# Own-token products with raw weights as the stationary operand, in plain fp32, in the place of split weights that stream

## Chip, cores and metric

One Trainium2 chip, a program on all 8 of its cores. Each core computes everything that its own 64 output tokens need and talks to no other core. The time is device microseconds of the slowest core, the median of several executions.

## What is computed

The reference is a trunk of two layers over 528 tokens of 1024 channels (16 meta tokens ahead of 512), in fp32. Each layer is a half-step SwiGLU net, a token mixer, and a second half-step net; a last norm follows.

```python
def swiglu(h, w_in, w_out):
    u = h @ w_in
    gate, up = u[..., :D_FF], u[..., D_FF:]
    return (jax.nn.silu(gate) * up) @ w_out
...
    for layer in range(DEPTH):
        h = h + 0.5 * swiglu(rms_norm(h, g_ffn1[layer]), w_ffn1_in[layer], w_ffn1_out[layer])
        u = rms_norm(h, g_mix[layer])
        if layer % 2 == 0:
            h = h + attn_mixer(u, w_attn_in[i], b_forget[i], w_attn_out[i])
        else:
            h = h + pool_mixer(u, w_pool[i], pool_scale[i])
        h = h + 0.5 * swiglu(rms_norm(h, g_ffn2[layer]), w_ffn2_in[layer], w_ffn2_out[layer])
    return rms_norm(h, g_final)[:, N_META:]
```

D_FF is 2816. The attention mixer has 8 stick-breaking and 8 forgetting heads of 64 channels, taken in 8 pairs; the pooling mixer subtracts each token from trailing means over 2, 4, 8 and 16 tokens and maps each of 4 channel groups with a 256x256 matrix.

## The kernel before, in words

A core needs the first net, the keys and the values for all 528 tokens (T). Queries, the output projection, and every later stage are needed only for its own 64 tokens and a halo of 16, 80 in all (Q); the last net for 64 (OWN). These are the own-token stages.

**Weights** come as a stream of 300 units, each 128 partitions x 1024 columns of fp32, 512 KB (8 of them 384 KB): 68 of the first net, 8 each of keys (K_AT), queries (Q_AT), values (V_AT) and output projection (O_AT), 66 for each of the three own-token nets, and 2 for pooling. SyncE fetches them in order (`fetch`, L360) into raw places: 13 of `raw`, 8 of `more_raw` (free when the last value product is done), 9 of `kv_raw` (freed pair by pair as keys and values are used up). The table `SLOT` is made ahead of time from the order in which places come free; SyncE waits for a place in the order of the units.

**Splitting.** A unit that is used in fp32r is first split into a high and a low part: ScalarE copies it to `w_hi` (L814), VectorE subtracts (L1054) to `w_lo`, in a ring of 4. A product is then three passes (high x high, high x low, low x high).

**All-token products** (`in_step`, L404; L459 for the outgoing half of the first net) hold a 128x128 block of weights still and stream 264 tokens at a time, twice. The change leaves them as they are.

**Own-token products** hold the tokens still (128 channels x 80 tokens) and stream 512 columns of weights, in fp32r: queries at L498, the first three units of the output projection at L603, the nets of layer 0 and 1 at L654 (`chunk_in`, gate and up of 256 hidden channels) and L678 (`chunk_out`). Each unit takes six passes of 512 columns. The rest of the projection (L603, `raw,o_all`), pooling (L722) and the last net (L759, L780) stream raw weights in plain fp32; the last net puts two 64-token halves beside each other in the array. A plain fp32 product is issued as two loads and two passes in the trace, where the program has one matmul. Results have the tokens on partitions, so hidden activations and the stream are turned by TensorE (L635, L664, L734, L770), and pooling is a product with a band matrix (L711: 80 tokens x 128 channels held still in plain fp32, 64 columns streamed, then L722).

**Order on TensorE** is written out by hand. For pair i: the value product of the unit, inside it at step 5 the weighing of pair i-2 (L579), then `pair_scores(i)` (L549, L555), the turning of the values (L523) and of the probabilities of pair i-1 (L565). The next value product waits until VectorE has copied the turned values out (L1186). ScalarE makes the exponentials, VectorE the masks, maxima and scans. Between two own-token stages VectorE adds the product to the stream (L1264) before anything of the next stage can start.

## Time and profile before

| | |
|---|---|
| median of 3 runs | 870.89 us (869.45 to 871.53) |
| the profiled execution, its own time | 861.02 us |
| its span, core 1, the slowest | 859.2 us (854.9 to 859.2 over the cores) |
| TensorE matmul / weight load busy | 95% / 78% |
| VectorE / ScalarE busy | 55% / 42% |
| moved by DMA | 160.90 MB, mean 187 GB/s |

The profile is of one execution on the slowest core. Times in its rows are microseconds from the start of the span (us) or nanoseconds (ns); L404 is line 404 of the kernel. PE is the matmul, PEld the weight load of TensorE, which the trace records apart; DVE is VectorE, ACT ScalarE, SP SyncE. A matmul's recorded duration has its pipeline latency in it, so the pace of a stream of them is read from start to start. The granted clock of TensorE is given as a share of 2.4 GHz: 1.00 is 2.4 GHz, 0.50 is 1.2 GHz.

### The profile page before, as it was taken

What the parts mean: (1) busy time and instruction counts of PE and PEld (TensorE: products, weight loads), DVE (VectorE), ACT (ScalarE), POOL (GpSimd) and SP (SyncE); (2) the same over time, 40 slices, a digit from 0 to 9 for tenths busy, and PEclk for the clock granted to TensorE, in tenths of its full rate; (3) what the DMA queues carried; (4) which work ended last, traced back from release to release, by engine and by line L of the source; (5) the groups of instructions that cost most, each with busy time, mean ns of one, the idle gap of its engine ahead of it and who ended that gap; (6) DMA issues with size and microseconds to landing.
All of it is one profiled execution on the core that took longest, in us unless ns stands there. A gap on an engine that the chain in (4) does not pass through costs nothing.

```text
span 859.2 us, 13386 instructions; the slowest of 8 cores (854.9 to 859.2 us)
## 1 busy us (share of the span) xinstructions
PE 816.3 (95%) x5669; PEld 672.5 (78%) x5669; DVE 470.4 (55%) x571; ACT 360.0 (42%) x495; POOL 4.1 (0%) x12
## 2 busy tenths in 40 slices
PE   5999999999999999999999999999999999999765
PEld 4999999999999999999998888756665666642111
DVE  4754442344443344466536666759998999930001
ACT  5532221222221122244325444568888988821001
POOL 0000000000000000000000000000000000000000
PEclk9999999999999999999999999999999999999998
DMA  8943233233233213234136233699999999999995
GB/s 262 331 135 89 84 98 99 74 98 96 77 99 92 73 58 98 80 119 121 52 98 197 74 99 103 184 335 330 333 334 327 322 330 337 328 340 322 342 323 194
DMA packets 45306, 160.90 MB, mean 187 GB/s; under 512 B 5288, under 2 KB 5544, under 8 KB 45248
## 3 DMA queue, kind: packets, MB, share of 16 engines
q1 hardware_dynamic: 44800, 159.35, 58.0%
q8 instruction: 45, 0.74, 0.4%
q0 software_dynamic: 288, 0.57, 0.3%
q14 instruction: 13, 0.11, 0.0%
q10 hardware_dynamic: 160, 0.13, 0.0%
HBM read 159.77 MB, written 0.26 MB: 186 GB/s over the span
## 4 chain that ended last, share of the span: by engine, by line
PE 85%; DMA 10%; DVE 3%; ACT 1%; issue 1%; SPq 0%; DVEq 0%
PE pair L404 41%; PE pair L459 15%; PE pair L654 14%; PE pair L678 7%; DMA kv_raw<-weights 4%; DMA raw<-weights 3%; DMA more_raw<-weights 2%; PE pair L603 2%; PE pair L498 1%; PE pair L549 1%; PE pair L759 1%; PE pair L579 1%; PE pair L479 1%; PE pair L555 1%; DVE stats L1204 1%
## 5 line engine op out<-in xcount | busy, mean ns | idle before, releaser
L1054 DVE TENSOR_TENSOR w_lo<-raw,w_hi 128x1024 fp32r<-128x1024 f32 (+1 forms) x154 | 185.8, 1210 | 64.7 <-ACT w_hi L814 61.9
L404 PE MATMUL pair<-x_hi,w_hi 128*128 128x264 f32 x960 | 199.9, 289 | 14.7 <-DVE w_lo L1054 10.2
L814 ACT ACTIVATE w_hi<-raw 128x1024 fp32r<-128x1024 f32 (+1 forms) x154 | 160.5, 1043 | 105.4 <-PE pair L459 72.4
L404 PE MATMUL pair<-x_lo,w_hi 128*128 128x264 f32 x960 | 196.8, 287 | 0.0
L404 PE MATMUL pair<-x_hi,w_lo 128*128 128x264 f32 x960 | 195.8, 285 | 0.0
L404 PEld LDWEIGHTS pair<-x_hi,w_hi 128*128 128x128 f32 x960 | 150.3, 191 | 17.2 <-DVE w_lo L1054 11.6
L404 PEld LDWEIGHTS pair<-x_lo,w_hi 128*128 128x128 f32 x960 | 151.0, 190 | 0.0
L404 PEld LDWEIGHTS pair<-x_hi,w_lo 128*128 128x128 f32 x960 | 151.0, 191 | 0.0
L459 PE MATMUL pair<-hid_hi,w_hi 128*128 128x264 f32 x352 | 71.7, 285 | 0.0
L459 PE MATMUL pair<-hid_lo,w_hi 128*128 128x264 f32 x352 | 71.5, 285 | 0.0
L459 PE MATMUL pair<-hid_hi,w_lo 128*128 128x264 f32 x352 | 71.1, 283 | 0.0
L858 ACT ACTIVATE hid_hi<-hid_s 128x528 fp32r<-128x528 f32 x22 | 14.2, 646 | 103.7 <-DVE hid_s L1112 103.7
L654 PE MATMUL pair<-w_hi,px_hi 128*80 128x512 f32 x176 | 55.8, 398 | 1.7 <-DVE w_lo L1054 0.6
L459 PEld LDWEIGHTS pair<-hid_hi,w_lo 128*128 128x128 f32 x352 | 54.7, 189 | 0.0
L654 PE MATMUL pair<-w_lo,px_hi 128*80 128x512 f32 x176 | 54.7, 392 | 0.0
L459 PEld LDWEIGHTS pair<-hid_lo,w_hi 128*128 128x128 f32 x352 | 54.6, 188 | 0.0
L654 PE MATMUL pair<-w_hi,px_lo 128*80 128x512 f32 x176 | 54.4, 390 | 0.0
L459 PEld LDWEIGHTS pair<-hid_hi,w_hi 128*128 128x128 f32 x352 | 54.4, 189 | 0.0
L1054 DVE TENSOR_TENSOR w_lo<-kv_raw,w_hi 128x1024 fp32r<-128x1024 f32 x41 | 49.8, 1223 | 7.1 <-ACT w_hi L814 5.8
L1120 DVE SCALAR_TENSOR_TENSOR h<-pair,h 128x528 f32<-128x528 f32 x24 | 17.0, 708 | 53.9 <-PE pair L459 53.5
L855 ACT ACTIVATE silu_s<-gate_s 128x528 f32<-128x528 f32 x22 | 14.2, 647 | 75.3 <-DVE gate_s L1103 75.3
L814 ACT ACTIVATE w_hi<-kv_raw 128x1024 fp32r<-128x1024 f32 x41 | 43.3, 1057 | 2.2 <-PE pair L678 2.1
(176 smaller groups left out, 850.1 us busy)
## 6 DMA issues: line engine op xcount, KB each, us to landing
raw<-weights SPq DMA_DIRECT2D x178, 512.0 KB, 11.1
kv_raw<-weights SPq DMA_DIRECT2D x59, 512.0 KB, 18.8
more_raw<-weights SPq DMA_DIRECT2D x55, 512.0 KB, 18.5
raw<-weights SPq DMA_DIRECT2D x8, 384.0 KB, 3.5
h<-xT SPq DMA_DIRECT2D x8, 264.0 KB, 9.5
consts<-constants SPq DMA_DIRECT2D x1, 752.0 KB, 11.2
scale_row<-pool_scale POOLq DMA_DIRECT2D x2, 128.0 KB, 7.1
final_row<-g_final POOLq DMA_DIRECT2D x2, 128.0 KB, 8.7
```

The source lines that it names most:

```text
L404: mm = nc.tensor.matmul(psum[at][:, e, 0:HALF], w[:, blk], a[:, k, e * HALF:(e + 1) * HALF], start=(k == 0 and w is whi and a is x_hi), st ...
L459: mm = nc.tensor.matmul(psum[u % 4][:, e, 0:HALF], w[:, blk], a[:, l, e * HALF:(e + 1) * HALF], start=(l == 0 and w is whi and a is hid_hi ...
L479: mm = nc.tensor.matmul(psum[3][0:NH, e, 0:HALF], w[:, at], a[:, k, e * HALF:(e + 1) * HALF], start=(k == 0 and w is wf_hi and a is x_hi), ...
L498: mm = nc.tensor.matmul(psum[2][0:Q, e, :], a[:, k, 0:Q], w[:, e * 512:(e + 1) * 512], start=(k == 0 and a is x_hi and w is whi), stop=(k ...
L603: mm = nc.tensor.matmul(psum[0][0:Q, e, :], a, w[:, at], start=m == i == 0, stop=m == DK - 1)
L654: mm = nc.tensor.matmul(psum[1][0:n, c % 2, :], a[:, k, 0:n], w[:, at], start=(k == 0 and a is px_hi and w is whi), stop=(k == DK - 1 and ...
L678: mm = nc.tensor.matmul(psum[0][0:n, e, :], a[:, c % 2, t, 0:n], w[:, at], start=(begin and a is ph_hi and w is whi), stop=(end and w is wlo))
L814: nc.scalar.activation(w_hi[:, i % RING, 0:n], raw_of(v)[:, 0:n], ACT.Copy).then_inc(hi_ready, 1)
L855: nc.scalar.activation(silu_s[:, :], gate_s[:, :], ACT.Silu).then_inc(silu_ready, 1)
L858: nc.scalar.activation(hid_hi[:, l, :], hid_s[:, :], ACT.Copy).then_inc(hid_hi_ready, 1)
L1054: nc.vector.tensor_tensor(w_lo[:, i % RING, 0:n], raw_of(v)[:, 0:n], w_hi[:, i % RING, 0:n], ALU.subtract).then_inc(lo_ready, 1)
L1120: nc.vector.scalar_tensor_tensor(two(h[:, m, :]), pair(u % 4), 0.5, two(h[:, m, :]), ALU.mult, ALU.add)\
```

## The change

All own-token products change sides. A 128x128 block of a raw unit is held still, in plain fp32, and the 80 (or 64) tokens are streamed; a unit is 8 products, each filling one block of model columns. It holds for queries (`x_mix`, in the memory of `o_all`), projection, all three nets, pooling. Results have channels on partitions, as the all-token stages do, so the turns of stream, queries and hidden activations are gone; the norms of own tokens are sums over partitions by a product with a matrix of ones (`own_sums`), pooling is done by shifted adds on VectorE. Only the first net, keys and values are still split (`SPLIT`), in a ring of 3; the ring's memory becomes 6 more raw places after the values, `kv_raw` has 11, `raw` 16, and one lies in the memory of the sums: 42. In the attention the value products run two pairs ahead of the scores, with scores, turns and weighing put inside or between them. The output leaves the chip with channels on partitions and is turned on the host.

```diff
-RAW = 13
+RAW = 16
 MORE = 8
-KV = 9
-RING = 4
+KV = 11
+RING = 3
...
+RING_AT = RAW + MORE + KV
+SUMS_AT = RING_AT + 2 * RING
+
+
+def let_go(u):
+
+    return (SPLIT[RANK[u] - RING] if RANK[u] >= RING else -1) + 1 if u in RANK else u + 1
 
...
-_free += [(V_AT + DK - 1 + RING, RAW + s) for s in range(MORE)]
-_free += [(split_when(KV_LAST[j]), RAW + MORE + j) for j in range(KV)]
+_free += [(V_AT + DK, RAW + s) for s in range(MORE)]
+_free += [(WEIGHED_AFTER[KV_LAST[j]] + 1.5, RAW + MORE + j) for j in range(KV)]
+_free += [(V_AT + DK, RING_AT + s) for s in range(2 * RING)]
+_free += [(K_AT + 6.5, SUMS_AT)]
 for _u in range(UNITS):
     _at, _s = min(_free)
     _free.remove((_at, _s))
-    _free.append((_u + 1, _s))
...
+            pe.wait_ge(q_clear, 1)
+            pe.wait_ge(x_mix_ready, 1)
             for k in range(DK):
-                u = Q_AT + k
-                pe.wait_ge(lo_ready, RANK[u] + 1)
-                whi, wlo = w_hi[:, RANK[u] % RING, :], w_lo[:, RANK[u] % RING, :]
-                for a, w in ((x_hi, whi), (x_lo, whi), (x_hi, wlo)):
-                    for e in range(2):
-                        mm = nc.tensor.matmul(psum[2][0:Q, e, :], a[:, k, 0:Q], w[:, e * 512:(e + 1) * 512],
-                                              start=(k == 0 and a is x_hi and w is whi), stop=(k == DK - 1 and w is wlo))
+                w = landed_raw(Q_AT + k)
+                for m in range(DK):
+                    mm = nc.tensor.matmul(own_columns(2, m, Q), w[:, m * P:(m + 1) * P], x_mix[:, k, :],
+                                          start=False, stop=k == DK - 1, skip_group_check=True)
...
             def project(m):
 
-                u = O_AT + m
-                if m < O_SPLIT:
-                    pe.wait_ge(lo_ready, RANK[u] + 1)
-                    whi, wlo = w_hi[:, RANK[u] % RING, :], w_lo[:, RANK[u] % RING, :]
-                    parts = ((o_hi[:, m, :], whi), (o_lo[:, m, :], whi), (o_hi[:, m, :], wlo))
-                else:
-                    parts = ((o_all[:, m, :], landed_raw(u)),)
+                w = landed_raw(O_AT + m)
                 pe.wait_ge(o_ready, m + 1)
                 if m == 0:
-                    pe.wait_ge(v_ready, DK)
-                for e in range(2):
-                    at = slice(e * 512, (e + 1) * 512)
-                    for i, (a, w) in enumerate(parts):
-                        mm = nc.tensor.matmul(psum[0][0:Q, e, :], a, w[:, at], start=m == i == 0,
-                                              stop=m == DK - 1)
-                    if m == DK - 1 and e == 0:
-                        mm.then_inc(out_done, 1)
+                    pe.wait_ge(out_clear, 1)
+                for d in range(DK):
+                    mm = nc.tensor.matmul(own_columns(0, d, Q), w[:, d * P:(d + 1) * P], o_all[:, m, :],
+                                          start=False, stop=m == DK - 1, skip_group_check=True)
                 mm.then_inc(unit_done, 1)
 
...
+            values(0)
+            values(1, (2, turn_values, 0))
+            values(2, (2, turn_values, 1), (5, pair_scores, 0))
+            values(3, (2, turn_values, 2), (5, pair_scores, 1))
+            values(4, (2, turn_values, 3), (5, turn_probs, 0), (6, pair_scores, 2))
+            turn_probs(1)
+            turn_values(4)
+            weigh_values(0)
+            values(5, (5, pair_scores, 3))
...
-            weigh_values(DK - 2)
             project(3)
+            weigh_values(5)
+            pair_scores(7)
+            turn_probs(6)
             project(4)
-            turn_probs(DK - 1, 1)
-            turn_probs(DK - 1, 0)
             project(5)
-            weigh_values(DK - 1)
+            weigh_values(6)
+            turn_probs(7)
             project(6)
+            weigh_values(7)
             project(7)
 
...
+            def hidden_in(s, l):
+
+                u0, n = NETS[s]
+                c = s * FT + l
+                if l >= 2:
+                    pe.wait_ge(scaled_ready, c - 1)
+                for part in range(2):
+                    w = landed_raw(gate_unit(u0, l) + part)
+                    at = part * Q
+                    for k in range(DK):
+                        if l == part == 0 and k % 4 == 0:
+                            pe.wait_ge(x_own_ready, 2 * s + k // 4 + 1)
+                        mm = nc.tensor.matmul(psum[1][:, l % 2, at:at + n], w[:, k * P:(k + 1) * P], x_own[:, k, 0:n],
+                                              start=k == 0, stop=k == DK - 1, skip_group_check=True)
+                    mm.then_inc(unit_done, 1)
+
+            def hidden_out(s, l):
+
+                u0, n = NETS[s]
+                w = landed_raw(out_unit(u0, l))
+                pe.wait_ge(hid_own, s * FT + l + 1)
+                if l == 0:
+                    pe.wait_ge(out_clear, s + 2)
+                for d in range(DK):
+                    mm = nc.tensor.matmul(own_columns(0, d, n), w[:, d * P:(d + 1) * P], hid[:, l % 2, 0:n],
+                                          start=False, stop=l == FT - 1, skip_group_check=True)
                 mm.then_inc(unit_done, 1)
...
+            def net(s, norm):
+                for l in range(FT):
+                    hidden_in(s, l)
+                    if l == 0:
+                        own_sums(norm, NETS[s][1])
+                    else:
+                        hidden_out(s, l - 1)
+                hidden_out(s, FT - 1)
+
+            net(0, 0)
+            net(1, 1)
...
+                    dve.wait_ge(unit_done, gate_unit(u0, l) + 2)
+                    if c >= 2:
+                        dve.wait_ge(gu_silu, c - 1)
+                        dve.wait_ge(hid_own, c - 1)
+                    nc.vector.tensor_tensor(gu_s[:, l % 2, :, 0:n],
+                                            psum[1][:, l % 2, 0:2 * Q].rearrange("p (a q) -> p a q", a=2)[:, :, 0:n],
+                                            each_token(rinv_own, n, 2), ALU.mult).then_inc(scaled_ready, 1)
+                    dve.wait_ge(gu_silu, c + 1)
+                    if l >= 2:
+                        dve.wait_ge(unit_done, out_unit(u0, l - 2) + 1)
+                    nc.vector.tensor_tensor(hid[:, l % 2, 0:n], gu_s[:, l % 2, 1, 0:n], sil[:, l % 2, 0:n],
+                                            ALU.mult).then_inc(hid_own, 1)
...
+            for s, (factor, which) in enumerate(((1.0, G_FFN2), (0.5, G_FFN1B))):
+                dve.wait_ge(unit_done, NETS[s][0])
+                add_product(s, Q, factor)
```

The first place is TensorE around the queries: the end of the last key product (before L404, in the change L377), the queries, the start of the first value product. Before, the three L498 rows come eight times:

```order
L404 MATMUL pair<-x_hi,w_lo 128x264 x2
L498 MATMUL pair<-w_hi,x_hi 80x512 x2
L498 MATMUL pair<-w_hi,x_lo 80x512 x2
L498 MATMUL pair<-w_lo,x_hi 80x512 x2
L498 MATMUL pair<-w_hi,x_hi 80x512 x2
```

In the change (L472 is the query product; `o_all` is `x_mix` here):

```order
L377 MATMUL pair<-x_hi,w_lo 128x264 x2
L472 MATMUL pair<-o_all,raw 128x80 x64
L377 MATMUL pair<-x_hi,w_hi 128x264 x2
L377 MATMUL pair<-x_lo,w_hi 128x264 x2
L377 MATMUL pair<-x_hi,w_lo 128x264 x2
```

48 passes of 512 columns become 64 program products of 80 columns, each 128 channels wide.

The second place is TensorE from the last two projections into the first own-token net. Before:

```order
L579 MATMUL pair<-turned,kv 64x80 x10
L603 MATMUL pair<-raw,o_all 80x512 x4
L635 MATMUL pair<-consts,h_tok 128x80 x8
L654 MATMUL pair<-w_hi,px_hi 80x512 x2
L654 MATMUL pair<-w_lo,px_hi 80x512 x2
L654 MATMUL pair<-w_hi,px_lo 80x512 x2
L654 MATMUL pair<-w_hi,px_hi 80x512 x2
```

In the change (L556 weighs the values, L568 is the projection, L630 gate and up, L615 the sums of squares, L642 the outgoing product):

```order
L537 MATMUL pair<-consts,e_buf 80x80
L568 MATMUL pair<-o_all,raw 128x80 x8
L556 MATMUL pair<-turned,kv 64x80 x10
L568 MATMUL pair<-o_all,raw 128x80 x8
L630 MATMUL pair<-x_own,raw 128x80 x16
L615 MATMUL pair<-squares_own,consts 128x80 x8
L630 MATMUL pair<-x_own,raw 128x80 x16
L642 MATMUL pair<-hid,raw 128x80 x8
```

The weighing of the last pair now stands between the last two projections, and nothing of TensorE's lies between the last projection and the net, where the turns were.

The third place is TensorE in the attention, around the weighing. Before, between two value products (L404):

```order
L549 MATMUL pair<-kv,q_t 80x264 x4
L555 MATMUL pair<-decay_hi,sel_r 80x264 x2
L555 MATMUL pair<-decay_lo,sel_r 80x264 x2
L523 MATMUL pair<-consts,v_t 112x128 x4
L523 MATMUL pair<-consts,v_t 80x128
L565 MATMUL pair<-consts,probs 112x80 x4
L565 MATMUL pair<-consts,probs 80x80
L565 MATMUL pair<-consts,probs 112x80 x4
L565 MATMUL pair<-consts,probs 80x80
L404 MATMUL pair<-x_hi,w_hi 128x264 x2
```

In the change, at the same place (L537 turns the probabilities, L498 the values):

```order
L537 MATMUL pair<-consts,fox_buf 112x80 x4
L537 MATMUL pair<-consts,fox_buf 80x80
L537 MATMUL pair<-consts,e_buf 112x80 x4
L537 MATMUL pair<-consts,e_buf 80x80
L498 MATMUL pair<-consts,v_t 112x128 x4
L498 MATMUL pair<-consts,v_t 80x128
L556 MATMUL pair<-turned,kv 64x80 x10
L377 MATMUL pair<-x_hi,w_hi 128x264 x2
```

The weighing came out of the value product and stands behind the turn of the values, and the scores went into it.

## Rows read from the trace of the kernel before

**Rows 1.** The page: busy time of the engines.

```profile
PE 816.3 (95%) x5669; PEld 672.5 (78%) x5669; DVE 470.4 (55%) x571; ACT 360.0 (42%) x495; POOL 4.1 (0%) x12
```

**Rows 2.** Core 1 by stage: stretch, length, busy time by engine, clock, DMA share, GB/s.

```profile
20.00:456.00 436.00, 435.15 (x3572) 433.13 (x3572) 202.02 (x231) 125.07 (x155) 1.71 (x3) 1.00 0.35 104
456.00:467.00 11.00, 11.00 (x49) 7.03 (x48) 9.34 (x9) 8.50 (x8) 0.00 (x0) 0.99 0.59 184
467.00:567.30 100.30, 96.23 (x808) 78.87 (x806) 64.64 (x107) 48.66 (x103) 0.00 (x0) 0.97 0.48 143
567.30:661.50 94.20, 93.34 (x427) 60.59 (x426) 85.05 (x91) 79.01 (x97) 0.10 (x1) 1.00 0.99 332
661.50:757.30 95.80, 94.02 (x428) 60.52 (x426) 88.50 (x96) 78.56 (x96) 2.02 (x4) 1.00 1.00 330
757.30:767.40 10.10, 8.35 (x43) 4.60 (x42) 4.52 (x12) 2.89 (x10) 0.00 (x0) 0.83 0.99 345
767.40:852.80 85.40, 68.04 (x300) 18.26 (x299) 5.78 (x14) 5.62 (x10) 0.00 (x0) 1.00 0.95 318
852.80:859.20 6.40, 0.50 (x8) 0.44 (x8) 1.80 (x5) 1.17 (x5) 0.00 (x0) 0.63 0.15 41
```

**Rows 3.** Timeline, core 1: start, length, operation, count, [idle before it].

```profile
431.65 1.04 PE L487 MATMUL pair<-consts,h 128*80 128x128 f32 x8
470.26 0.83 PE L530 MATMUL pair<-consts,turned 80*128 80x80 f32 x8
487.13 0.48 PE L404 MATMUL pair<-x_hi,w_hi 128*128 128x264 f32 x2 [0.58 <-DVE kv L1186]
551.74 0.43 PE L603 MATMUL pair<-w_hi,o_hi 128*80 128x512 f32 x1 [0.58 <-DVE kv L1186]
560.35 0.86 PE L565 MATMUL pair<-consts,probs 80*112 80x80 f32 x10
561.05 1.88 PE L603 MATMUL pair<-raw,o_all 128*80 128x512 f32 x4
569.13 0.66 PE L654 MATMUL pair<-w_hi,px_hi 128*80 128x512 f32 x2 [0.49 <-ACT px_hi L961]
```

**Rows 4.** Loads and passes by shape: count, busy us, mean ns, idle before.

```profile
L603 PEld LDWEIGHTS pair<-raw,o_all 128*80 128x80 f32 x20 | 2.8, 149 | 4.1 <-issue 3.9
L711 PEld LDWEIGHTS pair<-band_s,h_tok 80*128 80x128 f32 x16 | 1.9, 191 | 1.8 <-DVE band_s L1309 1.8
L565 PE MATMUL pair<-consts,probs 80*112 80x80 f32 x64 | 6.3, 232 | 0.0
```

**Rows 5.** Timeline, core 1: the band product and its two readers.

```profile
760.27 2.00 PE L711 MATMUL pair<-band_s,h_tok 80*128 80x64 f32 x16 [0.93 <-DVE band_s L1309]
761.41 0.42 DVE L1314 TENSOR_TENSOR x_pool<-pair,gains 128x256 f32<-128x256 f32 x1 [1.20 <-PE pair L711]
762.30 0.42 DVE L1314 TENSOR_TENSOR x_pool<-pair,gains 128x256 f32<-128x256 f32 x1 [0.47 <-PE pair L711]
```

**Rows 6.** Timeline, core 2: the same two readers.

```profile
759.15 0.42 DVE L1314 TENSOR_TENSOR x_pool<-pair,gains 128x256 f32<-128x256 f32 x1 [1.69 <-PE pair L711]
760.86 0.42 DVE L1314 TENSOR_TENSOR x_pool<-pair,gains 128x256 f32<-128x256 f32 x1 [1.28 <-PE pair L711]
```

**Rows 7.** Core 2 by stretch, columns as in rows 2.

```profile
745.00:757.00 12.00, 11.50 (x50) 6.42 (x48) 8.17 (x12) 8.20 (x14) 0.00 (x0) 1.00 1.01 351
758.00:760.00 2.00, 2.00 (x12) 2.00 (x11) 0.42 (x1) 0.00 (x0) 0.00 (x0) 0.50 1.02 342
760.00:764.00 4.00, 3.90 (x20) 2.54 (x19) 1.27 (x3) 0.05 (x1) 0.00 (x0) 0.50 0.99 303
765.00:770.00 5.00, 4.48 (x29) 2.04 (x30) 1.26 (x4) 0.63 (x3) 0.00 (x0) 1.00 1.00 332
812.00:850.00 38.00, 26.74 (x117) 6.30 (x117) 2.73 (x7) 2.99 (x7) 0.00 (x0) 1.00 0.86 292
```

**Rows 8.** Timeline, core 1: the first step of the tail.

```profile
852.83 0.76 DVE L1357 SCALAR_TENSOR_TENSOR h_last<-pair,h_last 128x256 f32<-128x256 f32 x2 [6.23 <-PE pair L780]
```

849 lines of the change are left out of this document (291 added, 558 removed).

## Prediction

> **What bounds the kernel now.** I read the page first: TensorE matmul is busy 95% of the span [rows 1]. The stage table then tells what such a busy engine is limited by in each stage [rows 2]. From 20 to 567 us, the DMA share is 0.35 to 0.59 and the clock is near 1.00: TensorE is the bound there. From 567.3 us on the DMA share is 0.95 to 1.00 at 318 to 332 GB/s, and TensorE has little idle time in the net from 567.3 to 661.5 (0.9 of 94.2 us). Both are near their limits there: a unit of 512 KB takes 524288 / 332 = 1.58 us to fetch, and 66 units in 94.2 us are 1.43 us each on TensorE (fetched ahead of use). In the last net TensorE is busy 68.0 of 85.4 us and waits for units: DMA is the bound. The end is 6.4 us of norm and store. So the own-token stages after 567.3 us have room for at most 1.58 us of TensorE per unit; what a unit takes there decides the change.
>
> **The price of a unit.** The new product holds 128 columns of weights still and streams 80 tokens, in plain fp32. A plain fp32 product is two loads and two passes: the projection's two products of 512 columns stand as x4 in 1.88 us, 0.43 us a pass [rows 3], so two cycles of 2.4 GHz for each column. 80 columns are then 160 cycles, 0.067 us. The load must be priced too. The only plain fp32 product of the trace that holds 128 columns still and streams a few is the band product, 80 rows deep, 64 columns streamed. Its 16 passes take 2.00 us [rows 5], and its two readers on VectorE, each released by 8 passes, start 0.89 us apart: 0.111 us a pass. 64 columns alone would be 0.053. The streaming is hidden behind something twice as long, and the load is that: mean load durations are 149 ns for 80 columns and 191 ns for 128 [rows 4], 0.88 ns a column, so 128 columns hold the load path for some 0.11 us. On core 2 the readers start 1.71 us apart [rows 6] at clock 0.50 [rows 7]: 0.214 us a pass, which is 256 cycles at 1.2 GHz, with the 64 columns (0.107) wholly inside. So the load is the pace, and 80 columns (0.067) still hide under it. I take **0.111 us a pass at 2.4 GHz, 0.2135 at 1.2 GHz**, 1.78 and 3.42 us for a unit's 16 passes. Lower bound: 0.070 us, from the ten turns of L565, which hold 112 columns still and stream 80: 0.86 us [rows 3] less one recorded duration, 0.232 [rows 4], by 9; they are transposes. Upper: load and streaming one after the other, 0.107 + 0.067 = 0.174 at full clock. I take the band product since it alone is a true fp32 product.
>
> The Trainium skill ("TensorE: Matmul & The Clock Gate", Back-to-back issue gap) gives a lone matmul N/2.4 + 2.5 ns, which for 160 cycles is 69 ns; by it a unit would take 1.11 us and DMA would stay the bound (third rival). The band product, at 0.111 for 128 cycles, does not agree.
>
> **The clock.** Core 2 stood at 1.00 up to 757 (TensorE busy 11.5 of 12 us), and then, in and after a gap, it ran the band product and fell to 0.50 while its passes followed each other without idle: from 758 to 760 it is busy 2.00 of 2.00 us, weight loads too, at 0.50 [rows 7]. It stayed at 0.50 from 760 to 764 and was back by 765, after pooling products of 256 columns. So passes paced by the load neither kept nor restored 2.4 GHz. Against this, from 812 to 850 the last net, busy 26.7 of 38 us, held 1.00. My reading: load-paced passes hold the clock that they find, a gap beside them makes it fall, and only denser work brings it back. In the change, everything from the projection on is load-paced, so once it falls nothing dense comes.
>
> It will find such gaps. Before the projection's end there is one new wait (the weighing of pair 7 now has nothing behind it: result to ScalarE and back, some 0.6 us). Then at the start of each net VectorE must add two halves and apply a gain before a product can start. The adds of two 256-column halves took 0.76 us [rows 8]; two of 320 are 0.95, the gain some 0.45, hand-overs 0.2: 1.6 us, against 1.8 before with turns of TensorE in it (567.3 to the first pass at 569.13) [rows 3]. I expect the clock to fall at the first of these on at least one of 8 cores, and the slowest core sets the time.
>
> **The change, part by part.**
> - Queries: 48 passes in 11.0 us before (0.23 each) [rows 2], now 8 units x 1.78 = 14.2: **+3.2** (clock whole, dense work on either side). Projection: 18 passes x 0.23 + 20 x 0.43 = 12.7 before, now 14.2: **+1.5**.
> - Turns of stream (L487, 0.8 of its 1.04 us before the next product could stand there) and queries (L530, 0.6 of 0.83): **-1.4** [rows 3].
> - Value products ahead: the wait of 0.58 us for L1186 stands seven times (first and last in [rows 3]): **-4.1**. Late next: the scores' chain before the projections; new waits, with the 0.6 above, **+1.6**. The scan, mask and exponentials keep their sizes; VectorE was busy 64.6 of 100.3 us [rows 2], so it covers.
> - First net, keys: a ring of 3 for 4. in 436 us ScalarE is busy 125 and VectorE 202, splits and all, for 3572 passes of TensorE (0.122 each, 48 to a unit: 5.9 us) [rows 2]: a split still has two units of TensorE's to hide in. Zero; if that cover failed, it would be some tenths of a us for each of 68 units.
> - 42 raw places: at most 1.58 us a unit is needed and TensorE takes 3.42 (or 1.78), so no unit is late; the splits of nets leave VectorE and ScalarE, which were covered. Zero, and no gain either, since DMA is no longer last.
> - Start of own-token nets: 567.3 + 3.2 + 1.5 - 1.4 - 4.1 + 1.6 = **568.1 us**.
> - Three nets: (66 x 16 + 16 for the sum of squares) = 1072 passes each, x 0.2135 = 228.9, together **686.6** (before: 94.2 + 95.8 + 85.4 [rows 2]).
> - Two gaps: **3.2**. Pooling: 10.1 before [rows 2]; now sums 3.4, two units 6.8, vector work some 6: **16** (bounds 10 to 20).
> - Tail: 6.4 before; now with 3.4 of sums instead of 0.5, and squares over more columns: **8.7**.
>
> Sum: 568.1 + 686.6 + 3.2 + 16 + 8.7 = 1282.6; the profiled execution's own time (861.0) stood 1.8 over its span: 1284.4. The median (870.9) stood 9.9 over that own time. Which stage that is I can't see; none of it need be in passes at 1.2 GHz, all of it may be in the rest. I add 4: **1288 us**.
>
> **Rivals.**
> 1. *The clock falls later.* If 1.6 us of idle isn't enough at the first net but is at the second: 1288 - 1072 x (0.2135 - 0.111) = 1288 - 110 = 1178. If only in pooling (some 8 us thin): 1068. For: the clock held in the 1.8 us at 567 us; against: that gap had dense passes on either side.
> 2. *The clock holds or comes back.* 1288 - 3 x 110 - 6 (sums, pooling and tail at full speed) = 952, TensorE-bound by the load. For: 812 to 850 at 1.00 [rows 7]; against: core 2 at 0.50 through back-to-back passes. The same page of the Trainium skill (Loop structure matters more than you think) says that products following immediately stay warm; by it this would be the outcome, and core 2's rows from 758 to 760 do not bear it out.
> 3. *Faster: the load is hidden* as in the turns of L565, some 0.07 us a pass, 1.11 us a unit. Its place is every own-token unit; it decides below 0.098 us a pass, where 16 passes cost less than a fetch. Then DMA is the bound from the last value product on, whose end comes 7 us earlier (queries -2.1, turns -1.4, six waits -3.5): 861 - 7 = 854, median 864, and 42 places keep the fetch going. Against: rows 5 and 6.
> 4. *Load and streaming in a row*: over 1700 us at half clock. Against: at 0.50, 0.214 us left no room for another 0.107.
>
> **Numbers.** Forecast (first net on) 0.68; rival 1 0.14; rival 2 0.06; rival 3 0.06, of which 0.05 faster and 0.01 no change; rival 4 and others 0.06. The predicted time is that of the forecast. The range holds it and rival 1: from 1050 (1068 less the unsure gaps) to 1315 (pooling, waits in the projection with the clock already down, +10 of the median). Faster by over 0.2%, about what a measurement can tell: 0.05; within: 0.01; slower: 0.94.
>
> **What would show it.** Right: granted clock 1.00 to about 568 us and 0.50 from there on in the stage table of the slowest core; passes of L630 and L642 0.213 us apart with loads of some 333 ns back to back; DMA share near 0.45 in the nets, no wait for a landing; VectorE under 20% there. Wrong: a clock of 1.00 in a net with passes 0.111 apart (rival 2 or 1); passes 0.07 apart with waits for landings (rival 3); a value product that still waits over 0.5 us for L1186's successor.

## The result, and the profile after

The changed kernel takes 1316.86 us (median of 4 runs, 1314.43 to 1326.37) against 871.21 for the kernel before on the same chip: a ratio of 1.512, 95% interval 1.508 to 1.517, so 51% slower. The profiled execution took 1316.82 us; its span is 1314.9 on core 6, the slowest. The forecast was 1288 with a range up to 1315: the outcome is 28.9 us above the forecast and just outside the range. Where the cores of one die showed a lower clock than the others in one execution, that execution is left out of the ratios (1326.37 us here, 996.84 in experiment 6, 902.64 in experiment 8).

The page of the changed kernel: busy time by engine, then, for 40 equal slices of the span, the granted clock and the bytes moved.

```profile
PE 1279.3 (97%) x7904; PEld 1263.8 (96%) x7904; DVE 321.5 (24%) x517; ACT 208.3 (16%) x349; POOL 2.1 (0%) x8
...
PEclk9899999999999999855555555555555555555555
...
GB/s 187 298 85 95 94 86 92 93 80 70 95 99 94 100 181 62 126 301 173 153 159 150 154 160 148 133 152 160 148 157 158 147 111 143 149 77 0 0 1 8
```

In [rows 1] the load path was busy 78% of the span; now loads are busy as long as passes. The clock falls in the 17th slice and is at half from the 18th to the end, and where DMA moved over 320 GB/s before, it moves some 150 in the first two nets. Stage by stage on core 6, columns as in [rows 2]:

```profile
20.00:462.30 442.30, 440.92 (x3577) 438.62 (x3576) 203.82 (x234) 127.16 (x158) 1.78 (x3) 0.98 0.34 111
462.30:476.50 14.20, 14.20 (x130) 14.20 (x129) 1.93 (x2) 1.06 (x1) 0.00 (x0) 1.00 0.68 236
476.50:549.90 73.40, 71.10 (x629) 64.08 (x628) 41.96 (x75) 29.14 (x63) 0.00 (x0) 1.00 0.23 77
549.90:553.50 3.60, 0.15 (x6) 0.03 (x1) 3.31 (x8) 0.88 (x2) 0.00 (x0) 0.71 0.86 296
553.50:599.40 45.90, 45.02 (x262) 40.36 (x262) 8.83 (x16) 11.56 (x29) 0.00 (x0) 0.50 0.82 271
601.00:829.80 228.80, 228.73 (x1072) 228.76 (x1072) 14.10 (x48) 8.85 (x26) 0.00 (x0) 0.50 0.50 158
831.50:1060.20 228.70, 228.70 (x1072) 228.70 (x1072) 14.02 (x48) 8.82 (x25) 0.00 (x0) 0.50 0.47 152
1060.20:1076.50 16.30, 10.71 (x50) 10.31 (x50) 8.21 (x19) 1.61 (x4) 0.00 (x0) 0.50 0.20 64
1076.50:1305.30 228.80, 228.80 (x1074) 228.80 (x1073) 13.18 (x48) 8.93 (x26) 0.00 (x0) 0.50 0.19 58
1305.30:1314.90 9.60, 3.88 (x17) 3.50 (x17) 2.74 (x7) 1.06 (x3) 0.00 (x0) 0.50 0.13 28
```

Each net has 1072 passes in 228.8 us, 0.2134 us apart; the last net streams 64 columns instead of 80 and takes as long. Three lines of the stage table are not as forecast: the first (6.3 us longer than the 436.0 of core 1 in [rows 2], at a mean clock of 0.98), the fourth, a gap of TensorE that the prediction did not have, and the fifth, the projection, which already runs at 0.50. The timeline of core 6 around that gap:

```profile
549.14 0.92 PE L556 MATMUL pair<-turned,kv 112*64 112x80 f32 x20
549.25 0.69 DVE L1006 COPY kv<-pair 112x512 f32<-112x512 f32 x1 [0.24 <-PE pair L498]
549.85 0.28 DVE L1007 COPY kv<-pair 80x128 f32<-80x128 f32 x1
550.05 1.24 DVE L1016 TENSOR_TENSOR_SCAN cum<-consts,e_buf 80x528 f32<-80x528 f32 x1
...
552.14 0.49 DVE L1033 TENSOR_SCALAR fox_buf<-fox_buf,stats 80x528 f32<-80x528 f32 x1
...
552.69 0.67 DVE L1059 MEMSET pair<- 128x320 f32 x2
...
553.51 0.90 PE L568 MATMUL pair<-o_all,raw 128*128 128x80 f32 x3 [3.45 <-DVE pair L1059]
```

The first projection product accumulates into a PSUM pair that VectorE must clear first. The clear (L1059) needs only the copies of the last turned value (L1006, L1007, done at 550.1), but stands in program order behind the scan and the probabilities of pair 5, so it ends at 553.4. On all eight cores TensorE sits idle for 3.45 us here. On core 6 the clock fell inside this gap; core 2 shows the same gap with another sequel:

```profile
543.70:547.20 3.50, 0.05 (x3) 0.06 (x1) 3.17 (x7) 0.88 (x2) 0.00 (x0) 1.00 0.95 338
547.20:548.30 1.10, 1.10 (x10) 1.10 (x11) 0.00 (x0) 0.00 (x0) 0.00 (x0) 1.00 1.00 372
548.30:551.70 3.40, 3.40 (x16) 2.16 (x15) 0.00 (x0) 0.00 (x0) 0.00 (x0) 0.50 1.02 389
551.70:574.00 22.30, 21.07 (x238) 19.25 (x237) 8.84 (x16) 11.35 (x29) 0.00 (x0) 1.00 0.99 323
574.00:575.80 1.80, 0.39 (x4) 0.23 (x3) 1.38 (x4) 0.85 (x2) 0.00 (x0) 0.95 1.00 321
575.80:600.00 24.20, 24.14 (x113) 24.17 (x114) 2.75 (x8) 2.17 (x5) 0.00 (x0) 0.50 0.79 287
```

There the clock fell at 548.3 and was back at 551.7, after scores of 264 streamed columns, held through the projection and fell about the start of the first net (574.0 to 575.8), the gap that the prediction had named. Cores 1 and 2 went this way, with spans of 1293.2 and 1289.7 us, within 11 us of the forecast's span of 1282.6; the six others went the way of core 6: they ran the same scores and stayed at 0.50. In the executions of 1316.89 and 1314.43 us, one core and five ended below 1298 us.

### The profile page after: what moved, and what is told of

The parts are those of the page before. It is cut to its first block, busy times and chain, and to the rows that moved or that the text cites. A ratio compares the mean times of both kernels' runs of the same rounds, so it can differ in the third digit from the quotient of the medians.

```text
span 1314.9 us, 17625 instructions; the slowest of 8 cores (1289.7 to 1314.9 us)
## 1 busy us (share of the span) xinstructions
PE 1279.3 (97%) x7904; PEld 1263.8 (96%) x7904; DVE 321.5 (24%) x517; ACT 208.3 (16%) x349; POOL 2.1 (0%) x8
## 4 chain that ended last, share of the span: by engine, by line
PE 95%; DVE 2%; DMA 1%; ACT 1%; issue 0%; SPq 0%; DVEq 0%
PE pair L630 34%; PE pair L377 26%; PE pair L642 17%; PE pair L432 10%; PE pair L568 2%; PE pair L615 1%; DMA raw<-weights 1%; PE pair L472 1%; PE pair L519 1%; PE pair L556 1%; PE pair L665 1%; PE pair L452 0%; PE pair L525 0%; PE pair L537 0%; PE pair L498 0%
## 5 line engine op out<-in xcount | busy, mean ns | idle before, releaser
L377 PE MATMUL pair<-x_hi,w_hi 128*128 128x264 f32 x960 | 200.7, 290 | 15.2 <-DVE w_lo L870 13.3
L377 PE MATMUL pair<-x_lo,w_hi 128*128 128x264 f32 x960 | 197.7, 288 | 0.0
L377 PE MATMUL pair<-x_hi,w_lo 128*128 128x264 f32 x960 | 197.0, 287 | 0.0
L630 PE MATMUL pair<-x_own,raw 128*128 128x80 f32 (+1 forms) x752 | 167.3, 421 | 1.5 <-DVE x_own L1083 1.5
L377 PEld LDWEIGHTS pair<-x_hi,w_hi 128*128 128x128 f32 x960 | 151.5, 193 | 17.5 <-DVE w_lo L870 14.7
L630 PEld LDWEIGHTS pair<-x_own,raw 128*128 128x128 f32 x752 | 164.3, 333 | 1.7 <-issue 1.7
L377 PEld LDWEIGHTS pair<-x_hi,w_lo 128*128 128x128 f32 x960 | 152.3, 193 | 0.0
L377 PEld LDWEIGHTS pair<-x_lo,w_hi 128*128 128x128 f32 x960 | 152.1, 192 | 0.0
L630 PE MATMUL pair<-x_own,kv_raw 128*128 128x80 f32 (+1 forms) x608 | 136.4, 421 | 0.0
L630 PEld LDWEIGHTS pair<-x_own,kv_raw 128*128 128x128 f32 x608 | 133.5, 333 | 0.0
L870 DVE TENSOR_TENSOR w_lo<-raw,w_hi 128x1024 fp32r<-128x1024 f32 (+1 forms) x84 | 100.6, 1198 | 65.0 <-ACT w_hi L684 64.7
L684 ACT ACTIVATE w_hi<-raw 128x1024 fp32r<-128x1024 f32 (+1 forms) x84 | 86.3, 1029 | 129.4 <-PE pair L432 72.4
L642 PE MATMUL pair<-hid,raw 128*128 128x80 f32 (+1 forms) x432 | 97.4, 421 | 0.0
L642 PEld LDWEIGHTS pair<-hid,raw 128*128 128x128 f32 x432 | 95.2, 333 | 0.0
L630 PE MATMUL pair<-x_own,more_raw 128*128 128x80 f32 (+1 forms) x400 | 88.5, 421 | 0.0
L630 PEld LDWEIGHTS pair<-x_own,more_raw 128*128 128x128 f32 x400 | 87.1, 333 | 0.0
L630 PE MATMUL pair<-x_own,ring_raw 128*128 128x80 f32 (+1 forms) x320 | 70.8, 421 | 1.5 <-DVE x_own L1083 1.5
L630 PEld LDWEIGHTS pair<-x_own,ring_raw 128*128 128x128 f32 x320 | 69.7, 333 | 1.7 <-issue 1.7
```

The costliest lines, as they stand in the source:

```text
L377: mm = nc.tensor.matmul(psum[at][:, e, 0:HALF], w[:, blk], a[:, k, e * HALF:(e + 1) * HALF], start=(k == 0 and w is whi and a is x_hi), st ...
L630: mm = nc.tensor.matmul(psum[1][:, l % 2, at:at + n], w[:, k * P:(k + 1) * P], x_own[:, k, 0:n], start=k == 0, stop=k == DK - 1, skip_grou ...
L642: mm = nc.tensor.matmul(own_columns(0, d, n), w[:, d * P:(d + 1) * P], hid[:, l % 2, 0:n], start=False, stop=l == FT - 1, skip_group_check ...
L684: nc.scalar.activation(w_hi[:, i % RING, 0:n], raw_of(v)[:, 0:n], ACT.Copy).then_inc(hi_ready, 1)
L870: nc.vector.tensor_tensor(w_lo[:, i % RING, 0:n], raw_of(v)[:, 0:n], w_hi[:, i % RING, 0:n], ALU.subtract).then_inc(lo_ready, 1)
```

## Experiments

Theory A is the prediction's: a pass takes the longer of its load (two cycles for each column held) and its stream; load-paced passes keep the clock that they find, a gap makes it fall, only denser work brings it back.

**1. The clear moved ahead** (`clear_early`).

```diff
                 values_out(m + 2)
+                if m == 5:
+                    dve.wait_ge(v_ready, DK)
+                    clear(0).then_inc(out_clear, 1)
                 stick_scan(m)
...
-            dve.wait_ge(v_ready, DK)
...
-            clear(0).then_inc(out_clear, 1)
```

> VectorE clears the accumulators of the projection as soon as the last turned value is out, ahead of the scan and the probabilities of pair 5; nothing else is changed. Theory A (the 3.7 us gap before the first projection product is the wait for that clear, and it is this gap that makes the granted clock fall there): the gap shrinks to under 1 us, the granted clock stays 1.00 until the first net starts, at about 576 us on core 6 instead of 601 (3.5 us of gap and 18.7 us of projection at half clock less; core 2, where the clock came back after 3.4 us, starts its first net at about 570 instead of 576), then 0.50 to the end. Time: 1317 - 22 = 1295 us. Rival B (the clock falls by then anyway, whatever the gap, since products paced by the load follow): gap gone, but the clock falls inside the projection; 1317 - 3.5 = 1313. Rival C (something other than the clear holds the first projection product, the unit's landing say): gap and time as they were, 1317.

Measured: 1300.68 us (1291.75 to 1309.05), ratio 1.499 (1.488 to 1.509). The idle time is 1.03 us instead of 3.45. In the profiled execution (1308.91 us) the clock held to the first net on seven cores, which end at 1284.4 to 1289.1 us; on core 4 it fell at 549.8 all the same, and that core, at 1307.1, sets the time. Of the three others one (1309.05) has one such core, and two (1291.75 and 1292.46) have none. Core 6, then core 4:

```profile
544.80:570.30 25.50, 24.14 (x261) 21.71 (x262) 11.09 (x20) 11.98 (x30) 0.00 (x0) 1.00 0.99 327
570.30:572.10 1.80, 0.33 (x4) 0.21 (x3) 1.44 (x4) 0.87 (x2) 0.00 (x0) 1.00 1.00 332
572.10:600.00 27.90, 27.90 (x131) 27.90 (x132) 2.99 (x9) 2.15 (x4) 0.00 (x0) 0.50 0.99 324
```

```profile
547.60:549.80 2.20, 2.20 (x18) 2.04 (x20) 2.13 (x4) 0.49 (x1) 0.00 (x0) 0.99 1.05 337
549.80:560.00 10.20, 10.20 (x63) 8.57 (x60) 4.49 (x9) 4.08 (x11) 0.00 (x0) 0.50 0.96 286
```

The wait was the clear, and with most of the gap the early fall went too, on all cores but one: shown. That one core still falls after 1.03 us of idle time, in two executions of four, means that the time of the whole kernel gains less than most of its cores.

**2. Dense work ahead of the first net** (`dense_first`).

```diff
             def net(s, norm):
+                if s in (0,):
+                    pe.wait_ge(x_own_ready, 2 * s + 2)
+                    for _ in range(8):
+                        nc.tensor.matmul(psum[3][:, 0, :], ident, consts[:, 0:512], start=True, stop=True)
```

> Ahead of the first own-token net alone, once its input is ready, TensorE runs 8 plain fp32 products of 512 streamed columns into a bank that nothing reads (work that the reference does not have); the rest is unchanged. Theory A (products paced by the load keep the clock that they find; a gap makes it fall; dense work brings it back): the clock is 1.00 by the end of the 8 products (about 10 us), the whole first net runs at 1.00 with passes 0.111 us apart and takes 119 us instead of 228.7, and the clock falls again in the 1.9 us gap before the second net and stays at 0.50: 1317 - 109 + 10 = 1218 us. Rival B (a run of load-paced products drives the clock down by itself): the first net falls back to 0.50 within some microseconds, 1317 + 10 - 5 = 1322. Rival C (once up, the clock stays up across gaps of 1.9 us): the second net too runs at 119 us, 1109.

Measured: 1212.38 us (1211.46 to 1213.30). Core 6: the dense products, the first net, the gap, the second net.

```profile
597.80:603.60 5.80, 5.77 (x7) 2.52 (x8) 0.65 (x2) 0.00 (x0) 0.00 (x0) 0.50 0.86 311
603.60:607.50 3.90, 3.90 (x10) 1.71 (x9) 0.00 (x0) 0.00 (x0) 0.00 (x0) 1.00 0.01 4
607.50:727.00 119.50, 119.50 (x1071) 119.35 (x1069) 13.14 (x45) 8.82 (x25) 0.00 (x0) 1.00 0.91 280
727.00:729.90 2.90, 1.43 (x14) 1.31 (x12) 2.31 (x6) 0.87 (x2) 0.00 (x0) 1.00 0.94 291
729.90:820.00 90.10, 90.10 (x425) 90.10 (x424) 5.80 (x20) 4.04 (x11) 0.00 (x0) 0.50 0.46 149
```

1071 load-paced passes hold 1.00 from first to last, 0.1115 us apart, and the same passes hold 0.50 after the gap (1.47 us idle): theory A, and rival B is out. Rival C holds on two cores: on cores 1 and 4 the clock survived the same gap, the second net ran at 1.00 too, and they end at 1101 us.

**3. More columns streamed** (`wide_nets`). In the nets' two products, with buffers and clears made 128 wide to match, and the first product of a net waiting for both halves of its input:

```diff
-mm = nc.tensor.matmul(psum[1][:, l % 2, at:at + n], w[:, k * P:(k + 1) * P], x_own[:, k, 0:n],
+mm = nc.tensor.matmul(psum[1][:, l % 2, at:at + P], w[:, k * P:(k + 1) * P], x_own_pad[:, k * Q:k * Q + P],
...
-mm = nc.tensor.matmul(own_columns(0, d, n), w[:, d * P:(d + 1) * P], hid[:, l % 2, 0:n],
+mm = nc.tensor.matmul(psum[0][:, d // 4, d % 4 * P:(d % 4 + 1) * P], w[:, d * P:(d + 1) * P], hid[:, l % 2, :],
```

> Every product of the three nets streams 128 columns instead of 80 (64 in the last net): the 48 (64) columns more are neighbouring data, their results are never read, the results that count are the same. More columns are streamed for each load. Theory A (the load of 128 columns paces a pass at 256 cycles, so 128 streamed columns hide under it, and with the stream as long as the load the products are dense enough to bring the clock back): granted clock 1.00 within some microseconds of each net's start, passes 0.111 us apart, nets of some 122 us: 1317 - 3 x 107 = 996 us. Rival B (only what is loaded counts, or the fall is for good in such fp32 products): clock 0.50, passes 0.2135, 1317. Rival C (stream and load do not overlap fully): passes longer than 0.2135 at 0.50, over 1500.

Measured: 992.04 us (991.77 to 992.31), ratio 1.146 (1.143 to 1.148). Core 6, the first net:

```profile
598.00:604.20 6.20, 6.18 (x29) 6.20 (x30) 0.95 (x2) 0.00 (x0) 0.00 (x0) 0.50 0.82 282
604.20:720.00 115.80, 115.80 (x1039) 115.80 (x1039) 13.14 (x45) 8.83 (x25) 0.00 (x0) 1.00 0.85 285
```

1.6 times the columns streamed, and 325 us less: 128 columns take no longer than 80 under the same load (0.1115 us), and they bring the clock back from 0.50 after some 6 us, with TensorE's instructions otherwise the same.

**4. Both edits** (`early_wide`): the diffs of 1 and 3 together.

> Both edits at once: the accumulators of the projection are cleared ahead of pair 5's scan (as in clear_early), and the nets stream 128 columns (as in wide_nets). What is computed is the same. Theory A (with the clock held, what is left of the slowdown is the load's pace, 1.79 us for a unit on TensorE against 1.58 for its fetch and 1.43 in the kernel before): no core falls before the first net or only one or two do, clock 0.96 to 0.98 on every core, passes 0.111 to 0.112; the cores of wide_nets whose clock came back in the projection stood at 969 us, less 2.4 for the shorter gap: 967 to 972 where no core falls early, 988 where one does. Rival B (something else than load and clock is also lost): over 1000.

Measured: 970.19 and 984.88 us. In the profiled execution, the longer one, cores 3 and 6 fell by the same gap of 1.03 us (982.9 and 979.2 us); the six others end at 960.9 to 968.0. So with the clock nearly whole the change costs 970 - 860 (the kernel before, beside it), some 110 us: in them are still some microseconds at half clock at the start of each net. The other 336 of its 446 us are the clock, with 2.4 for the shorter gap.

**5. Fewer columns held** (`hold96`, `hold64`), 80 streamed. For 96, and 64 alike:

```diff
-matmul(psum[1][:, l % 2, at:at + n], w[:, k * P:(k + 1) * P], ...
+matmul(psum[1][0:96, l % 2, at:at + n], w[:, k * P:k * P + 96], ...
-matmul(own_columns(0, d, n), w[:, d * P:(d + 1) * P], ...
+matmul(own_columns(0, d, n)[0:96, :], w[:, d * P:d * P + 96], ...
```

> In the three nets every product holds the first 96 of its 128 columns of weights; the other 32 are left out, so a quarter of each net's outputs is not computed. 80 columns are streamed as before. Theory A (a pass takes the longer of its load, two cycles for each held column, and its stream, two cycles for each streamed one): load 192 cycles against 160, so passes of 0.080 us at clock 1.00 and 0.160 at 0.50. If the stream's share of the pass (0.83 against 0.62 in the changed kernel) is enough to bring the clock back, a unit takes 1.28 us and DMA is the bound of the first two nets: about 905 us; if it is not, 1317 - 3 x 57 = 1146. Rival B (a product that holds more than 64 columns costs 256 cycles a pass whatever it holds): passes of 0.107 or 0.2135, at the low clock 1317.

> As in the run that holds 96, but 64 of 128 columns are held and half of each net's outputs is not computed; one product for each tile, not two. Theory A: load 128 cycles, stream 160: the stream is the pace, 0.067 to 0.069 us a pass at clock 1.00, the clock comes back; a unit takes 1.1 us, DMA is the bound (1.6 us a unit) in the first two nets; about 890 us. It also tells what the run with two halves meant, where two passes stood in 0.069 us: if a lone half takes 0.069 a pass, the two halves ran side by side in the array; rival B: if it takes 0.035, a pass of 64 held columns is simply twice as fast and nothing ran side by side. Where the passes of the two-halves run stopped for 1 to 3 us after every 127 passes, this run has half the instructions for a unit: theory A (the stops are loads of instructions that come behind the weights' traffic) has them half as often per unit; rival (they are waits for units to land) has them as before.

Measured: 986.57 us with 96 held, 871.51 with 64 (one run each). Core 2, 96 held first: about the start of the first net, the rest of it, 30 us out of it; then pooling with the start of the last net, and the rest of that net, where 64 columns are streamed:

```profile
594.00:605.10 11.10, 9.63 (x55) 9.44 (x53) 2.34 (x6) 0.87 (x2) 0.00 (x0) 0.50 0.96 294
605.10:693.00 87.90, 87.90 (x1033) 87.90 (x1033) 13.14 (x45) 8.83 (x25) 0.00 (x0) 1.00 0.99 315
610.00:640.00 30.00, 30.00 (x356) 30.00 (x355) 4.01 (x15) 1.89 (x7) 0.00 (x0) 1.00 0.98 317
...
796.00:816.00 20.00, 19.84 (x110) 19.66 (x110) 3.65 (x10) 2.69 (x5) 0.00 (x0) 0.50 1.01 326
816.00:970.00 154.00, 154.00 (x965) 154.00 (x964) 10.61 (x41) 5.24 (x21) 0.00 (x0) 0.50 0.29 96
```

With 64 held:

```profile
610.00:640.00 30.00, 30.00 (x438) 30.00 (x436) 5.11 (x18) 2.43 (x9) 0.00 (x0) 1.00 1.00 333
```

Each run leaves out what the other 32 or 64 columns of a tile would have given. A pass takes 30 / 356 = 0.0843 us with 96 held, and 0.1115 (experiments 2 and 3) with 128: 0.85 ns for each column held, two cycles of 2.4 GHz. With 64 held it is 30 / 438 = 0.0685: the stream of 80 (0.067) is the pace. The load is the pace in the changed kernel: shown. The time with 96 held missed theory A's 905 by 82 us for one reason: 80 streamed against 96 held brought the clock back in the first net, and it held through the second, but 64 against 96 in the last net did not, after the gaps of pooling: 965 passes of 0.160 us at 0.50.

**6. Two halves** (`halves`): every product of the nets in two, each holding 64 columns.

```diff
+for r in range(2):
+    rows = slice(HD * r, HD * (r + 1))
-    mm = nc.tensor.matmul(psum[1][:, l % 2, at:at + n], w[:, k * P:(k + 1) * P], ...
+    mm = nc.tensor.matmul(psum[1][rows, l % 2, at:at + n], w[:, k * P + HD * r:k * P + HD * (r + 1)], ...
```

> In the three nets each product that holds 128 columns of weights becomes two that hold 64 of them and stream the same 80 columns (64 in the last net): twice as many passes, the same results. Theory A (a pass takes the longer of its load, two cycles a held column, and its stream, two cycles a streamed column): a load of 64 columns is 128 cycles, the stream of 80 is 160, so the stream is the pace, the products are dense and the clock comes back: 0.067 us a pass, 0.267 for what took 0.427, nets of 80 columns 143 us, the last one (64 columns, 128 cycles each) 115 to 120: 1317 - 2 x 86 - 110 = 1035 us. Rival B (the clock does not come back): 0.133 us a pass at 0.50, nets of 286 us, about 1480. Rival C (a pass costs 256 cycles whatever it holds): nets of 457 us, about 2000.

Measured: 935.91 us (931.71 in the profiled execution), ratio 1.078 (1.075 to 1.082), 100 us better than theory A, all rivals further off. The passes come in pairs, 0.069 us from pair to pair, as long as one lone half takes in experiment 5: the halves, in different columns of the array, load and stream side by side. A unit of 32 passes is 1.1 us of TensorE at 1.00 then, but the passes stop for 1 to 3 us, mostly after every 127 of them, and the clock is not whole: its mean is 0.84 from 578.4 to 799 us on core 2, with 3.4 us at 0.50 behind some of the stops and 0.81 for most of the time after 643 us. In experiment 7 that core shows neither in the first two nets; what brings the 0.81 isn't shown.

**7. The same with less fetched** (`halves_less_fetched`). Most units of the nets are fetched with an eighth of their columns, and the products read old weights in the rest.

```diff
 def unit_cols(u):
+    if u >= FFN_AT[0] and TAKEN[u] > 0 and not POOL_AT <= u < POOL_AT + 2:
+        return P
```

> The run with two halves, but 173 of the 198 units of the nets are fetched with 128 of their 1024 columns (64 KB instead of 512), so the products read old weights in the rest and the results are not the reference's; TensorE's instructions are the same. Theory A (the stops of 1 to 3 us after every 127 passes are loads of TensorE's instructions, which wait behind the weights on the DMA engines): with little else on the DMA engines they shrink to under 0.3 us; passes stay in pairs of 0.069 us at clock 1.00, a net of 80 columns takes 66 x 16 x 0.069 = 73 us, and the time is 936 - (220 - 146) = about 862 us (less if the last net gains too). Rival B (TensorE can't be given instructions faster than this, traffic or not): stops as before, about 930. Rival C (the granted clock below 1.00 is what lengthens it): stops and time in between, with the clock at 0.8 in the nets as before.

Measured: 848.49 us (one run). The same 30 us on core 2, of `halves`, then of this run:

```profile
610.00:640.00 30.00, 22.90 (x587) 22.09 (x585) 3.40 (x12) 1.61 (x6) 0.00 (x0) 0.94 1.00 331
```

```profile
610.00:640.00 30.00, 30.00 (x874) 30.00 (x871) 5.11 (x18) 2.44 (x9) 0.00 (x0) 1.00 0.24 64
```

Without the weights' traffic the stops are gone (874 passes, 0.0343 us each). They cannot come from the engine's own rate. The trace of `halves` tells what they wait for: it has a DMA queue of kind "instruction" with packets of 16 KB. The changed kernel has 62 of them for 7904 passes and as many loads, `halves` 87 for 11072, so one for some 255 of TensorE's instructions, or 127 passes. Packets, MB and share, in the changed kernel and in `halves`:

```profile
q8 instruction: 62, 1.02, 0.3%
```

```profile
q8 instruction: 87, 1.43, 0.6%
```

From 580 to 799 us core 2 of `halves` has 24 stops of over 0.6 us that end on no semaphore. Each has such a packet in it or just ahead of it, and the passes go on 0.9 to 1.6 us after the packet ended; 9 of the 33 packets come without a stop. So the stops are waits for instructions. What the traffic does to them is shown less: a packet takes 1.0 us in `halves` and 1.2 in the run with less fetched (30 packets, no stop), so it is not the packet itself that gets longer; that it is asked for or begun too late is argued. `hold64`, with half the instructions to a unit, has no stop in its first net at the same 333 GB/s.

**8. The attention order alone, in the kernel before** (`before_two_ahead`, `before_two_ahead_b`). TensorE's order is the changed kernel's, with two buffers for each head; nets and queries are those of before. All eight units of the projection go in plain fp32 in both runs, which was priced at 1.1 us more.

```diff
-for i in range(DK):
-    values(i)
-    pair_scores(i)
-    turn_values(i)
...
+values(0, (4, lambda _: turn_queries(), 0))
+values(1, (2, turn_values, 0))
+values(2, (2, turn_values, 1), (5, pair_scores, 0))
...
```

The second run differs by one line of the planner:

```diff
-    _free.append((_u + 1, _s))
+    _free.append((_u + 1 + (RING if O_AT <= _u < O_AT + DK else 0), _s))
```

> The kernel before with one part of the change alone: value products two pairs ahead, in the changed kernel's order on TensorE, VectorE and ScalarE, with two buffers for each head's probabilities; queries, turns and the three nets are those of before, and all eight units of the projection go in plain fp32 streamed by 512 columns (32 passes of 0.43 us instead of 18 x 0.23 + 20 x 0.43: +1.1 us). As the prediction had it (value waits -4.1, new waits +1.6): -2.5 + 1.1 = -1.4 us, 0.2% faster. Rival B (the waits only move: in the changed kernel a value product with its scores, turns and weighing takes 10.62 us from start to start against 10.78 before, so six of them give 1.0): between -1.0 and 0, + 1.1: within 0.2% of before. Rival C (without the new waits the whole 4.1 shows): -3.0 us, 0.35% faster.

> The run before_two_ahead with one number changed in the planner of raw places: a unit of the projection gives its place back later in the plan (it is used raw by TensorE, not split ahead), so that no fetch stands in SP's queue behind such a place while others are free. There the queue waited 37 us in one piece for the projection's products and the DMA share from 520 to 540 us was 0.01, against 0.36 in the kernel before. Theory A (the 10.6 us that before_two_ahead lost are 2.7 MB fetched later: the last nets are bound by DMA, and each 512 KB not fetched ahead costs 1.6 us; the work on TensorE is within 1 us of before): with the places given back in order most of that is fetched before the nets start, and the time is 865 to 870. Rival B (the loss comes from the order of the products itself or from the plain fp32 projection): 877 as before. If A holds and the two-ahead order still gives places of keys and values back one pair (10.6 us) later than before, some 2 to 4 us stay lost: 868.

Measured: 877.08 us, ratio 1.0123 (1.0103 to 1.0143), 1.2% longer and outside all three expectations; and 861.88 with the planner's line, ratio 1.0017 (1.0008 to 1.0027), beside a kernel before of 860.41 (865.42 beside the first run). From 540 to 570 us, the first run on core 3 and the second on core 1, and the waits of SP's queue in the first from 440 to 600:

```profile
540.00:570.00 30.00, 28.08 (x219) 15.63 (x219) 15.92 (x28) 16.26 (x41) 0.00 (x0) 1.00 0.68 207
540.00:570.00 30.00, 27.20 (x210) 14.18 (x209) 17.00 (x30) 14.85 (x38) 0.00 (x0) 1.00 0.92 294
```

```profile
SPq L364 <- PE pair L618: 49.8, 8, 37.2
```

In the first run a fetch queued for a place that the projection still used kept every later fetch waiting for 37 us, so less was fetched ahead (207 against 294 GB/s here; from 520 to 540 us both runs fetch little, 1 and 28 GB/s, against 103 before), and the DMA-bound nets paid for it at the end. With the planner's line the time is that of before to within 0.2%, with the projection's 1.1 us in it: rival B of the first expectation.

## Why the prediction came out as it did

**Right in kind, wrong in the place where the clock falls.** The bound, the sign, the pass and the clock's fall were as predicted. The step that failed is that the clock falls "at the first of these" gaps, priced as if that were the start of the first net (568.1 us, all before it at 2.4 GHz). The text had counted a gap before the projection's end and gave it no stretch at half clock; and it missed the largest gap, the clear before the first projection product: 3.45 us idle, after which the clock was at half on all eight cores, and on six of them the whole projection ran at 0.50, 45.9 us on core 6 against 27.1 on core 2. Another sentence of it, that once the clock is down "nothing dense comes", is not so either: scores, turns and weighing stand among the projections. On cores 1 and 2 the clock was back right behind the first scores, on the six others it stayed at 0.50 through the same ones. Longer dense stretches did bring it back (experiments 2 and 3); what decides for a short one isn't shown.

The 1314.9 us of core 6 against the sum of 1282.6:

- **Ahead of the queries: +7.2.** They start at 462.3 us, where the sum has 455.1 (455.9 in the kernel before, less 0.8 for the stream's turns); on the other cores it is 455.3 to 459.5. Core 6 had a mean clock of 0.98 up to there, in a part of the program that the change hardly touches: it stood at 0.81 from 30 to 64 us, with 249 passes there against 279 on core 3, which stood at 1.00: some 3.7 us. Core 7 had such a stretch too. The rest isn't explained.
- **Queries:** 14.2 us as predicted, 0.111 a pass between dense stages, at 1.00.
- **Values to projection's end: +24.1** on core 6 (122.9 us from 476.5 to 599.4, against 98.8), +5.3 on core 2. The 18.8 between them are the projection at half clock (45.9 against 27.1 us). The 5.3 are 3.5 for the unforeseen clear, 1.7 for the 3.4 us at half clock, and some 0.1 of all else.
- **Value waits, -4.1: mis-sized.** The copy that ended the old waits of 0.58 us [rows 3] still ends one of 0.23. The timeline of TensorE on core 6:

```profile
529.07 0.48 PE L377 MATMUL pair<-x_hi,w_hi 128*128 128x264 f32 x2 [0.23 <-DVE kv L1007]
...
539.68 0.47 PE L377 MATMUL pair<-x_hi,w_hi 128*128 128x264 f32 x2 [0.23 <-DVE kv L1007]
```

  From value to value it is 10.61 us now. In the kernel before it was 10.78 (508.66 to 519.44, also on TensorE's timeline): 0.17 gained where 0.58 was counted. The rest went to other gaps between turns, weighing and values. Experiment 8 found the order worth nothing in the kernel before. Six or seven such misses are some 3 us, and yet all else of this stretch came to some 0.1, so that other terms of it were too dear by about as much; that they cancel is luck, and which terms they are isn't shown.
- **Three nets: 686.3, predicted 686.6: -0.3.** The load was the right price; 0.2134 and 0.1115 us a pass, and the slope in experiment 5 gives the mechanism that was taken from one product of 16 passes.
- **Gaps, pooling, tail: +0.1, +0.3, +0.9** (gaps of 1.6 and 1.7 us, 16.3, 9.6). **Outside the span:** 1.9 where 1.8 was taken, and nothing more for the median, where 4 were added: -4.

7.2 + 24.1 - 0.3 + 0.1 + 0.3 + 0.9 = 32.3, the whole of 1314.9 - 1282.6, and 4 less for the median: 28.3 of the 28.9 us. The rest is rounding.

**The range.** Its upper end had 27 us for pooling, waits in the projection "with the clock already down" and the median. The projection at half clock costs 18.8 alone, against core 2, and has its price in the prediction's own pass (128 passes x 0.1025 are 13.1, and its turns, scores and weighing slow down with them). It should have been a rival of its own, above the forecast: the rivals on the clock all had it fall later, none earlier. By how little the time left the range, 1.9 us, is chance: core 6 had lost its 3.7 us at 0.81 on top, core 3, with none, ended at 1312.1, and one execution took 1314.43.

**Rivals.** On no core did the clock first fall later, in this kernel. Cores 1 and 4 of experiment 2 show that it can last through such a gap, so that this rival was no empty one. Rival 2 (952 us with the clock whole) is what experiment 4 built: 970, with the first gaps still in. Rival 3's 0.07 us a pass is what `hold64` gave, with half of the weights. The Trainium skill ("TensorE: Matmul & The Clock Gate", LDWEIGHTS) gives a load as its columns divided by 1.2, in ns, 107 for 128: the trace agrees for plain fp32 at 2.4 GHz, with 0.111 a pass, and at 1.2 GHz it is 0.2134. Its rule that products following immediately stay warm (Loop structure matters more than you think) is true of load-paced products only if they start at 1.00: they stay in either state. Nothing in the DMA share or the landings spoke against the rest: no wait for a landing, DMA share 0.47 to 0.50 in the first two nets, VectorE 6% busy there (14.1 of 228.8 us).

## What to carry to other kernels

Price a product by the columns that it holds as well as by those that it streams, and hold the side that is reused: a pass with 128 columns of fp32 weights held costs 0.111 us at full clock, where streaming its 80 columns would take 0.067, and a kernel whose passes are all paced by the load cannot win back a clock that a gap has taken. When a stage loses its dense work, look for every gap ahead of it, in program order on the engine that clears, copies or scans, and price all that follows the first at half clock; here 3.5 us of idle time brought 19 more, and 1.0 us still did on one core. Where such passes can't be avoided, streaming columns of no use (128 for 80) was worth 325 us, and splitting the held block in two halves side by side 381 us, with waits for instructions taking part of the gain back (experiments 6 and 7).

## What the runs showed of the hardware

- Two products that hold 64 columns each, in different halves of the array, run side by side even in plain fp32: 0.0343 us a pass against 0.0685 for one half alone. The Trainium skill ("TensorEngine Tiling (Array Packing)", When to Use Tiling) states column tiling for 64 held columns; the trace agrees, with the full factor of 2.
- TensorE's passes stopped for 1 to 3 us after every 127 of them, 24% of the time from 610 to 640 us of `halves`, while DMA moved 331 GB/s, and did not at 64 GB/s. The Trainium skill ("Runtime: NRT & Kernel Launch", Instruction fetch mechanics) has instructions fetched by DMA in blocks of 256, a cost "mostly hidden". 127 passes with their loads are 254 instructions, and each stop has a packet of the instruction queue in it or just ahead, so the count fits; hidden it was not here.
- The same gap does not have the same effect on every core: 1.03 us of idle time brought the clock down on one of eight cores (on two in `early_wide`), 1.47 us in `dense_first` on six of eight, 3.45 us on all eight, on two of them for a few microseconds only. A change that depends on the clock's surviving a gap must be judged by its slowest core, over several runs.
